# First two levels of a block triangular inverse on compact 64x64 diagonal tiles in an eight-core decoder layer

## The edit

At the first two levels only the two 64x64 diagonal tiles of each matrix are kept: the upper one on partitions 0 to 63 and the lower one on partitions 64 to 127, both at columns 0 to 63. Each product becomes two matmuls of 64x64x64, one on each half of the partitions. `y` has 8 of them, `z2` 16. `SQ` and `Ys` are used over 256 columns, `z2` writes one bank (`ZB[v % 2]`) and has one DVE copy for a level. `expand` makes half as many elements. The full U is a new tile `UF`, zeroed once by POOL. A new ACT step `full` copies the two diagonal tiles of U into it after the second level (two copies of 64x256), and the last level writes its block straight into `UF`. `s2` reads `UF` and waits for `full` too. The place of `full` is half a unit behind `z2` of the second level; no other entry of the plan changes. The masks shrink.

```diff
-LAG = {"x_load": 0.65, ...
+LAG = {"full": 0.5, "x_load": 0.65, ...
...
+                if step[2] == LEVELS - 2:
+                    add(pos + LAG["full"], "full", h, step[1])
...
-        TU = sb("TU", [P, 2, 2, GC, P])
-        Ys = sb("Ys", [P, GC, P])
+        TU = sb("TU", [P, 2, 2, GC, 64])
+        UF = sb("UF", [P, 2, GC, P])
+        Ysq = sb("Ys", [P, GC * P])
...
+        HALF = (slice(0, 64), slice(64, P))
...
-        TUZ = 2 * LEVELS - 1
+        TUZ = LEVELS
...
                     for c in range(GC):
+                        at = slice(c * 64, (c + 1) * 64)
                         if v < LEVELS - 1:
-                            mm = pe.matmul(SQ[:, c * P:(c + 1) * P], A[:, GC * g + c, :], TU[:, g % 2, 1, c, :],
+                            for r in HALF:
+                                mm = pe.matmul(SQ[r, at], A[r, GC * g + c, r], TU[r, g % 2, 1, c, :], start=True,
+                                               stop=True)
...
-                        for half in range(2):
-                            for c in range(2):
-                                pe.matmul(ZB[half][:, c * P:(c + 1) * P], Ys[:, 2 * half + c, :], T_[:, 2 * half + c, :],
-                                          start=True, stop=True)
-                                mm = pe.matmul(ZB[half][:, (2 + c) * P:(3 + c) * P], T_[:, 2 * half + c, :],
-                                               Ys[:, 2 * half + c, :], start=True, stop=True)
-                            mm.then_inc(z_mm, 1)
...
+                    T_, Z = TU[:, g % 2, 0, :, :], ZB[v % 2]
+                    for c in range(GC):
+                        if v < LEVELS - 1:
+                            for r in HALF:
+                                pe.matmul(Z[r, c * 64:(c + 1) * 64], Ys[r, c, :], T_[r, c, :], start=True, stop=True)
+                            for r in HALF:
+                                mm = pe.matmul(Z[r, (GC + c) * 64:(GC + c + 1) * 64], T_[r, c, :], Ys[r, c, :],
+                                               start=True, stop=True)
...
+                    mm.then_inc(z_mm, 1)
...
                     pe.wait_ge(tu, TUZ * (NG * h + g + 1))
+                    pe.wait_ge(u_full, NG * h + g + 1)
...
-                    pe.matmul(TR, TU[:, g % 2, 1, c, :], Rt[:] if i else vb[:, 0, :], start=True, stop=True)\
+                    pe.matmul(TR, UF[:, g % 2, c, :], Rt[:] if i else vb[:, 0, :], start=True, stop=True)\
...
+                elif kind == "full":
+                    h, g = a
+                    act.wait_ge(tu, TUZ * (NG * h + g) + LEVELS - 1)
+                    for r in HALF:
+                        op = a_(UF[r, g % 2, :, r], TU[r, g % 2, 1, :, :])
+                    op.then_inc(u_full, 1)
...
-                    for half in range(2 if v < LEVELS - 1 else 1):
-                        dve.wait_ge(z_mm, TUZ * gi + 2 * v + half + 1)
...
+                    dve.wait_ge(z_mm, TUZ * gi + v + 1)
+                    if v < LEVELS - 1:
+                        dve.copy_predicated(TU[:, g % 2, :, :, :],
+                                            level[:, v, :, :][:, :, None, :].to_broadcast([P, 2, GC, 64]),
+                                            ZB[v % 2][:].rearrange("p (s c n) -> p s c n", s=2, c=GC)).then_inc(tu, 1)
+                    else:
+                        dve.tensor_copy(UF[0:64, g % 2, :, 64:P],
+                                        ZB[v % 2][0:64, 0:GC * 64].rearrange("p (c n) -> p c n", c=GC)).then_inc(tu, 1)
...
+                    if gi == 0:
+                        pool.wait_ge(w_lo, 2 * NW)
+                        pool.memset(UF[:, :, :, :], 0.0)
```

More of the change, by code:

```diff
@@ L358, in constants @@
     rows, cols = r[:, None], r[None, :]
-    level = np.zeros((P, LEVELS, 2, P), np.float32)
-    for v in range(LEVELS):
+    level = np.zeros((P, LEVELS - 1, 2, 64), np.float32)
+    for v in range(LEVELS - 1):
         b = BB << v
         m = (rows // (2 * b) == cols // (2 * b)) & ((rows // b) % 2 == 1) & ((cols // b) % 2 == 0)
-        level[:, v, 0], level[:, v, 1] = m, m.T
+        for side, full in enumerate((m, m.T)):
+            level[:, v, side] = np.concatenate([full[0:64, 0:64], full[64:P, 64:P]])
     padded = L - OWN * (core + 1)
@@ L380, in constants @@
         "c_upto": np.where(rows <= cols, 0.0, MASKED).astype(f),
-        "c_block": (rows // BB == cols // BB).astype(f),
+        "c_block": ((rows % 64) // BB == cols[:, 0:64] // BB).astype(f),
         "c_id16": np.tile(np.eye(BB, dtype=f).reshape(1, -1), (P, 1)),
@@ L447, in build @@
         upto = sb("upto", [P, P])
-        block_ = sb("block16", [P, P])
+        block_ = sb("block16", [P, 64])
         id16 = sb("id16", [P, BB * BB])
-        level = sb("level", [P, LEVELS, 2, P], U8)
+        level = sb("level", [P, LEVELS - 1, 2, 64], U8)
         keys = sb("keys", [P, L])
@@ L950, in _ @@
                         pe.wait_ge(g_dve, GATE_DG)
-                    T_, U_ = TU[:, g % 2, 0, :, :], TU[:, g % 2, 1, :, :]
-                    if v < LEVELS - 1:
-                        for half in range(2):
-                            for c in range(2):
-                                pe.matmul(ZB[half][:, c * P:(c + 1) * P], Ys[:, 2 * half + c, :], T_[:, 2 * half + c, :],
-                                          start=True, stop=True)
-                                mm = pe.matmul(ZB[half][:, (2 + c) * P:(3 + c) * P], T_[:, 2 * half + c, :],
-                                               Ys[:, 2 * half + c, :], start=True, stop=True)
-                            mm.then_inc(z_mm, 1)
[L960 to L964, removed]
+                    T_, Z = TU[:, g % 2, 0, :, :], ZB[v % 2]
[6 more added lines that the diff above has]
+                                               start=True, stop=True)
+                        else:
+                            mm = pe.matmul(Z[0:64, c * 64:(c + 1) * 64], T_[0:64, c, :], Ys[0:64, c, :], start=True,
+                                           stop=True)
+                    mm.then_inc(z_mm, 1)
                 elif kind == "s1":
@@ L1769, in _ @@
                     wait(pool, tr_mm, GC * (gi - 1))
+                    if gi == 0:
+                        pool.wait_ge(w_lo, 2 * NW)
+                        pool.memset(UF[:, :, :, :], 0.0)
                     for side in range(2):
[L1771 to L1775, removed]
+                        rows = TC[:, side, GC * g:GC * (g + 1), None, :].to_broadcast([P, GC, 64 // BB, BB])
+                        mask = block_[:, :].rearrange("p (b j) -> p b j", b=64 // BB)[:, None, :, :]\
+                            .to_broadcast([P, GC, 64 // BB, BB])
+                        op = pool.tensor_tensor(TU[:, g % 2, side, :, :].rearrange("p c (b j) -> p c b j", b=64 // BB),
+                                                rows, mask, ALU.mult)
                     op.then_inc(expanded, 1)
```

28 lines of the change are left out of this document (12 added, 16 removed).

## The program it belongs to

```python
m = jnp.where(strict, jnp.einsum("bhncd,bhnsd->bhncs", k_beta, k) * decay, 0.0)
eye = jnp.eye(CHUNK, dtype=jnp.float32)
t_inv = lax.linalg.triangular_solve(eye + m, jnp.broadcast_to(eye, m.shape),
                                    left_side=True, lower=True)
u = jnp.einsum("bhncs,bhnsd->bhncd", t_inv, v_beta)
w = jnp.einsum("bhncs,bhnsd->bhncd", t_inv, k_beta * jnp.exp(g_cum)[..., None])
...
def step(state, xs):
    u_i, w_i, a_i, qd_i, kd_i, gl_i = xs
    v_new = u_i - jnp.einsum("bhcd,bhde->bhce", w_i, state)
    ...
    state = (state * jnp.exp(gl_i)[..., None, None]
             + jnp.einsum("bhcd,bhce->bhde", kd_i, v_new))
```

## The kernel as it stood

| | |
|---|---|
| median of three runs (818.16 to 823.0) | 820.64 us |
| profiled execution, device time | 822.07 us |
| its span on the slowest core (core 5) | 820.3 us |
| spans of the eight cores | 808.8 to 820.3 us |
| PE busy / DVE / ACT / POOL | 88% / 61% / 40% / 28% |

### Its profile

How to read it: one execution, slowest core, us unless ns; L and a number is a source line. 1 busy time by engine, 2 the same in 40 slices (tenths; PEclk the granted TensorE clock), 3 DMA queues, 4 the chain that set the end, 5 groups by cost and what they waited for, 6 DMA issues and landing times.

```text
span 820.3 us, 16228 instructions; the slowest of 8 cores (808.8 to 820.3 us)
## 1 busy us (share of the span) xinstructions
PE 720.5 (88%) x6157; PEld 520.4 (63%) x6157; DVE 498.4 (61%) x1165; ACT 326.5 (40%) x738; POOL 230.1 (28%) x472
## 2 busy tenths in 40 slices
PE   2899679896899999999899989999998889986785
PEld 1576445775657556897566558895665468974542
DVE  3678564476578467655785575548856636365715
ACT  4655341336255342363453324444623232533511
POOL 1231035452120537211214564013035451102011
PEclk9899889998999999999999999999999999998599
DMA  6553121323020022220201221200210311023201
GB/s 190 153 175 139 9 74 41 86 60 87 15 54 14 19 73 67 63 75 2 58 1 32 70 70 40 60 28 17 54 32 22 91 40 34 22 84 97 71 26 52
DMA packets 46076, 49.05 MB, mean 60 GB/s; under 512 B 28912, under 2 KB 33712, under 8 KB 45872
## 3 DMA queue, kind: packets, MB, share of 16 engines
q1 hardware_dynamic: 46000, 48.02, 20.5%
HBM read 40.90 MB, written 7.11 MB: 59 GB/s over the span
## 4 chain that ended last, share of the span: by engine, by line
PE 58%; DVE 17%; ACT 7%; DMA 6%; issue 6%; POOL 3%; SPq 2%; ACTq 0%; POOLq 0%; DVEq 0%
PE bank L812 28%; PE bank L955 3%; DMA wst<-in_w 3%; PE bank L957 3%; PE bank L1072 3%; PE bank L1041 3%; PE bank L1016 2%; PE bank L935 2%; DVE Cv L1455 2%; DMA SC<-in_x 2%; DVE Ck L1455 2%; DVE W L1328 2%; PE bank L890 2%; PE bank L977 2%; PE bank L990 2%
## 5 line engine op out<-in xcount | busy, mean ns | idle before, releaser
L812 PE MATMUL bank<-xTh,W 128*128 128x512 f16 (+2 forms) x896 | 280.8, 370 | 0.0
L812 PE MATMUL bank<-xTl,W 128*128 128x512 f16 (+2 forms) x448 | 166.1, 371 | 0.0
L812 PEld LDWEIGHTS bank<-xTh,W 128*128 128x128 f16 x896 | 89.3, 100 | 81.7 <-issue 8.8
L812 PE MATMUL bank<-W,xTh 128*128 128x128 f16 x1280 | 114.8, 219 | 0.1
L812 PE MATMUL bank<-W,xTl 128*128 128x128 f16 x640 | 110.8, 219 | 0.0
L812 PEld LDWEIGHTS bank<-W,xTh 128*128 128x128 f16 x1280 | 100.3, 98 | 3.5 <-issue 1.8
L1774 POOL TENSOR_TENSOR TU<-TC,block 128x512 f32<-128x512 f32 x32 | 45.5, 1448 | 104.4 <-PE bank L990 95.5
L812 PEld LDWEIGHTS bank<-xTl,W 128*128 128x128 f16 x448 | 44.5, 99 | 32.3 <-issue 2.4
L812 PEld LDWEIGHTS bank<-W,xTl 128*128 128x128 f16 x640 | 62.6, 98 | 0.0
L1540 DVE COPY_PREDICATED TU<-level,bank 128x512 f32<-128x512 uint8 x64 | 45.2, 728 | 24.4 <-PE bank L957 24.1
L955 PE MATMUL bank<-TU,Ys 128*128 128x128 f32 x256 | 52.3, 287 | 6.4 <-ACT Ys L1079 6.3
(11 more groups left out here) (211 smaller groups left out, 1373.9 us busy)
## 6 DMA issues: line engine op xcount, KB each, us to landing
wst<-in_w SPq DMA_DIRECT2D x32, 512.0 KB, 3.8
SC<-in_x SPq DMA_DIRECT2D x16, 512.0 KB, 7.1
A<-g_scr SPq DMA_DIRECT2D x16, 256.0 KB, 4.4
a_scr<-A SPq DMA_DIRECT2D x16, 256.0 KB, 2.0
wst<-in_w_out SPq DMA_DIRECT2D x8, 512.0 KB, 3.4
keys<-in_c_keys SPq DMA_DIRECT2D x1, 1024.0 KB, 10.4
A<-a_scr SPq DMA_DIRECT2D x64, 8.0 KB
TC<-t_scr SPq DMA_DIRECT2D x16, 64.0 KB, 4.1
```

Source lines behind the costliest of these rows:

```text
L812: mm = pe.matmul(dst, lhs, rhs, start=start, stop=stop)
```

## A guess before measuring

The prediction took a full, in-order PE to bound the middle and a chain of waits the end. Terms -19.1 - 0.9 - 2 - 2 + 2 + 2 = -20 took the profiled 822.1 us to 802, 801 against the median; range 788 to 834.

## Measured

The edit saved 2.9% of the run time.

The changed kernel takes 796.7 us (median of 4 runs, 794.6 to 798.6) beside 820.9 (818.2 to 823.0) for the kernel before on the same chip: a ratio of 0.971, 95% interval 0.967 to 0.975, 24 us less. A second series on another chip gave 0.966 (0.964 to 0.968). The forecast was 801 from 788 to 834. Executions in which the cores of one die or of both ran at a lower granted clock than the rest, and so took longer, are left out everywhere.

A forecast was written before the change was run, and what follows sets the result against it.

The forecast's parts named there:

- Both rivals in which something takes turns: First two levels' matmuls: weight loads take turns, 60 ns a pass, 832 us; or quarters do, 66 ns, 839 us; 0.13 each.
- The rule weighed against the change: PSUM writes of `y` and `z2`: different row tiles cannot access one bank at once, which would mean 66 ns a pass.
- The third rival: PE gets through the levels sooner, then waits for `vn` and the walk; 13 to 20 us returned, 819 us; chance 0.08.
- Matmuls on the chain, -19.1: First two levels on PE: 22 `y` save 0.18 us each, 27.5 `z2` save 0.55 each, at 33 ns a pass.
- DVE, -2: One masked copy of 728 ns fewer per level; counted only at three chain places with both copies in a row, 0.7 each.
- POOL, -2: `expand` halves from two of 1448 ns to two of about 0.72 us; it stands on the chain at two places.
- `full`, +2: ACT's 32 added copies of 64x256 might delay `vn` of the walk; between 0 and 13 us, taken as +2.
- ACT's `y` copy, -0.9: Copy of 512 columns becomes 256, 0.22 us less each; PE waited for `Ys` four times, so 0.9 us saved.
- Busy times: Expected engine totals over the whole run: DVE down by 23 us, POOL down by 22, ACT up by 6.
- Given back after 720 us, +2: At the kernel's end, blocks stand among waits for output weights at the lower clock; three levels at 0.75 lost.

The follow-up runs named there:

- in_turn: Changed kernel with all passes on partitions 0 to 63 ahead of those on 64 to 127, same instructions in another order; ratio 0.997 to the kernel before.
- two_banks: Changed kernel with the two quarters of each `z2` product written to different PSUM banks, `y` keeping its one; mean span 787.1 us in one run.
- pe_only: Kernel before with only its first two levels' `y` and `z2` matmuls split into 64x64 quarters, other engines' work as before; ratio 0.984 to the kernel before.
- full_twice: Changed kernel with ACT's copies for `full` made a second time into unused columns; ratio 0.967 to the kernel before, mean span 787.3 us.
- dve_pool_back: Changed kernel with an added DVE operation ahead of each first- and second-level copy and POOL's expansion done twice; ratio 0.981 to the kernel before.
- after_again: The changed kernel itself, unaltered, run again on another chip; ratio 0.966 to the kernel before, mean span 786.9 us.
- ys_wide: Changed kernel with ACT's copy of `y` over 512 columns again, as in the kernel before; ratio 0.967 to the kernel before, mean span 788.3 us.

## Looking back

### Why the prediction was right, and where it was not

**Right: the sign, the rivals and the mechanism.** The quarters work at once: 29 ns a pass where 33 were taken, 58 if they go one after the other (66 in the forecast, `in_turn`). Both rivals in which something takes turns have fallen by the blocks' own times. The rule weighed against the change (the Trainium skill, "TensorEngine Tiling (Array Packing)", Restrictions and Gotchas: different row tiles go to different banks) does not show here: with one bank a pass takes 29 ns, and `two_banks` runs a block in the same 1.08 us. The third rival, a gain eaten by waits, did not come for the whole change: PE is idle for 97.3 us, before 96.8. With the matmuls alone a part of it did (`pe_only`, 103.7). The blocks measure 0.61 and 1.08 us where 0.61 and 1.14 were named, the chain loses 29 us at the levels' lines where 20 were, and PE's wait for `vn` went from 12.3 to 11.8.

**Wrong: which term carries it.** The total, -20 against -24 us (-28 in the second series), was nearly right by luck, because terms missed in both directions.

- *Matmuls on the chain, -19.1.* The blocks shrank by more than forecast (25 us in all), but alone that gave 13.3 us (`pe_only`): PE then waits 6.9 us more for other engines, and its clock is lower. Behind the relief the same blocks are worth 25 us (`in_turn` against `full_twice`). The step that failed is to take a line's share of the chain as what comes back when that line shrinks, whatever the other engines do.
- *DVE, -2, and POOL, -2.* Both were sized by the places where the chain of the kernel before runs over them. With long blocks the time moves by 1 us (`in_turn`; 4 from the third group on, see the table below), with 12.8 us of waits gone and as much busy time added. With short blocks the relief is worth 6 to 7.5 us on DVE, 4 on POOL, 12.5 together, of which 9.0 are waits of PE. This is the term that was most mis-sized. That a copy off the chain holds back what stands behind it in DVE's queue (`S`, `Rt`, the convolutions) is argued: PE's waits for `S` and `Rt` are 13.8 and 7.1 us in `dve_pool_back` beside 13.4 and 5.4 in `after_again`, and the largest new wait is the one for POOL, 5.9.
- *`full`, +2, and ACT's `y` copy, -0.9.* Both measured nothing (`full_twice`, `ys_wide`). ACT's 13 us more hide.
- *Busy times.* POOL fell by 16 us, not 22: the median expansion takes the 0.72 us of the forecast, but those beside DVE's convolution take longer, 898 ns in the mean. DVE fell by 31, not 23: the copies give 21.9, and most of the rest is the convolution of `Cv`, which lasts 837 ns instead of 943 (mean of the cores) and still 929 in `pe_only`, where the expansion is as before. ACT rose by 7 where 6 was named.
- *The granted clock.* The sum has no term for it but the one after 720 us. Over the whole execution it went from 0.966 to 0.955.
- *Given back after 720 us, +2.* It was given back, but at the other end. How far each kernel is ahead of the one before, in us, at the first pass of a group's last `z2` (read from PE's timelines, mean of the eight cores, group 1 of 16 at 166.6 us of the kernel before, group 16 at 763.1):

| group | 1 | 2 | 4 | 8 | 12 | 16 |
|---|---|---|---|---|---|---|
| changed kernel | -2.5 | -2.6 | 2.0 | 8.5 | 16.9 | 24.5 |
| `after_again` | -0.1 | -0.3 | 4.8 | 11.3 | 19.7 | 28.0 |
| `pe_only` | -0.9 | -0.1 | 1.2 | 5.3 | 10.0 | 12.4 |
| `dve_pool_back` | -1.6 | -1.4 | 1.2 | 5.6 | 10.6 | 14.5 |
| `in_turn` | -2.3 | -4.2 | -1.8 | -1.9 | -1.7 | -0.2 |

The first two groups gain nothing. The early rows of the timeline show why in the first: the `y` is through at 163.2, but the `Ys` copy stands on ACT behind the conversion of a weight block, which waited 5.51 us for its DMA, so `z2` starts at 167.30 after a wait of 4.07 us (2.17 at that place before). From there on the changed kernel gains 27.1 us in 14 groups, 1.9 a group, of which two levels of shorter blocks are 1.6; `pe_only` gains 12.5, `dve_pool_back` 15.9 and `in_turn` 4.0. So without the first two groups too the whole is more than the relief alone and the blocks alone together (4.0 + 12.5). From group 4 to 12 it is 14.9 against 0.1 + 8.8; of these 6 us the waits of PE make 0.8 (-0.3 against -2.4 + 2.9), and the rest is busy time. The last groups gain like those in the middle.

**Open.** The part of the second half that neither the DVE nor the POOL experiment gives back, some 3 us between `dve_pool_back` and `pe_only`, which ran on different chips (the single signal of a `z2`, the shorter `y` copy, the split `full` and the convolution beside a halved expansion differ), was not taken apart. Nor was the lower clock of `in_turn`, `pe_only` and the changed kernel, which carries the surplus of the two parts together.

### What to carry to other kernels

The parts of a change need not add up in time: here they gave 13 and 1 us alone and 26 to 28 together. Before that is put down to waits between engines, compare TensorE's idle time and its granted clock in each run: the relief took 12.8 us of waits away beside long blocks and 9.0 beside short ones, and the surplus was in the busy time. Products on two diagonal quarters of the array should be issued in alternation, as the order alone was worth 25 us here. In the first group the gain stopped behind a weight block that waited for its DMA, so look first at the places where the engine already waits for a DMA's follower.

### What was not expected of the hardware

- With the quarters one after the other, their passes still overlap at the one point where they meet (four passes in an entry at 493.31 and at 493.43, two elsewhere): by the trace, passes on partitions 64 to 127 start at 493.31, ahead of passes on 0 to 63 at 493.43 that stand before them in the list.
- POOL's expansion and DVE's convolution last longer side by side. With the expansion halved (726 against 1272 ns at the median) three operations of the convolution went from 4.52 to 3.01 us, though nothing in them was changed. That POOL's operation is what holds DVE's is argued from their times side by side and from `pe_only`, not tried by itself.
- Between 150 and 220 us the granted clock was 0.83 in the changed kernel and 0.83 in `pe_only`, against 0.95 before. In the 5 us from 165 it was 0.55, just behind the wait of 4.07 us, and the groups of four passes there are 0.21 us apart instead of 0.117, so close to the lower of the two levels (1.2 and 2.4 GHz). Before, the 20 us from 160 ran at 1.00. That the wait is what lowered it is argued from the order of events and was not tried; its length alone does not decide, as `in_turn` waits 1.49 us at that place and has 0.50 from 165 to 170, with PE busy for all of it, and the kernel before waits 2.17 and stays at 1.00.
